# One maximum instruction over the scores of both maps, in place of one for each map

## The edit

The four PSUM banks of the scores become one tensor, cut into the same two parts. The maximum of both maps is one reduction with a view of two rows of 768 (or 256) columns for each partition, giving two results. It waits for the scores of both maps and raises one semaphore, on which both exponentials wait. It stands where the maximum of the first map stood; in pairs 0 to 3 that is ahead of the low parts of the second map's transposes, while the maximum of the second map stood behind them.

```diff
-        sco = [ps("sco0", 1024), ps("sco1", 1024)]
+        scores_ = ps("sco", 2048)
+        sco = [scores_[:, 0:1024], scores_[:, 1024:2048]]
...
             def exp(m, g, k0):
...
-                act.wait_ge(S(f"max{m}"), c.at(f"sc{m}") + 1)
+                act.wait_ge(S("max"), c.at(f"sc{m}") + 1)
...
-            def maximum(m, g, k0):
-                slot = 2 * (g % 2) + m
+            def maxima(g, k0):
+
+                slot = 2 * (g % 2)
                 n = TOK if k0 == 0 else CTX
-                dve.wait_ge(S(f"scored{m}"), c.at(f"sc{m}") + 1)
-                nc.vector.tensor_reduce(NM[:, slot:slot + 1], sco[m][:, 0:n], AX_X, ALU.max, negate=True).then_inc(S(f"max{m}"), 1)
-                c.step(f"sc{m}")
+                for m in range(2):
+                    dve.wait_ge(S(f"scored{m}"), c.at(f"sc{m}") + 1)
+                    c.step(f"sc{m}")
+                both = scores_[:, :].rearrange("p (m k) -> p m k", m=2)[:, :, 0:n]
+                nc.vector.tensor_reduce(NM[:, slot:slot + 2], both, AX_X, ALU.max, negate=True).then_inc(S("max"), 1)
...
-                maximum(0, 0, 0)
-                maximum(1, 0, 0)
+                maxima(0, 0)
                 gqa_probs(0, 0)
                 for g, (j, i, q, k0) in enumerate(items):
                     after = items[g + 1] if g + 1 < len(items) else None
                     turned_lo((l, g, 0), 0 if j < 4 else P * (i % 2), k0)
                     if after:
-                        maximum(0, g + 1, after[3])
+                        maxima(g + 1, after[3])
                     if j < 4:
                         turned_lo((l, g, 1), P, k0)
-                    if after:
-                        maximum(1, g + 1, after[3])
                     if after and after[0] < 4:
                         gqa_probs(g + 1, after[3])
```

## The program it belongs to

```python
def gqa_attend(q, k, v):
    s = jnp.einsum('bqkgd,btkd->bkgqt', q * ATTN_SCALE, k).astype(jnp.float32)
    p = jax.nn.softmax(s, axis=-1).astype(v.dtype)
    return jnp.einsum('bkgqt,btkd->bqkgd', p, v)

def diff_attend(q, k, v, lam):
    s = jnp.einsum('bqhmd,bthmd->bhmqt', q * ATTN_SCALE, k).astype(jnp.float32)
    p = jax.nn.softmax(s, axis=-1)
    w = (p[:, :, 0] - lam * p[:, :, 1]).astype(v.dtype)
    return jnp.einsum('bhqt,bthe->bqhe', w, v)
```

## The kernel as it stood

| what | value |
|---|---|
| time, median of 3 runs | 2730.47 us (2727.69 to 2733.24) |
| profiled execution: its own time | 2733.09 us |
| profiled execution: span | 2731.2 us |
| TensorE busy (matmul) | 2471.4 us, 90% |
| VectorE busy | 1217.0 us, 45% |
| ScalarE busy | 1150.1 us, 42% |
| granted TensorE clock, mean | 0.961 |
| attention of layer 1, 100 to 560 us: TensorE / VectorE / ScalarE busy | 402.47 / 265.94 / 284.90 us |
| attention of layer 2, 1730 to 2045 us: TensorE / VectorE / ScalarE busy | 272.76 / 186.92 / 200.57 us |

### One profiled run, no edit

One profiled execution on the slowest core, in us unless ns is written; L12 is line 12 of the kernel. 1 busy time (PEld: TensorE's weight loads), 2 busy tenths in 40 slices (PEclk: granted clock), 3 DMA queues, 4 the chain that ended last, 5 costly groups with the idle time before them and its releaser, 6 DMA issues.

```text
span 2731.2 us, 34285 instructions
## 1 busy us (share of the span) xinstructions
PE 2471.4 (90%) x13556; PEld 2198.0 (80%) x13556; DVE 1217.0 (45%) x1810; ACT 1150.1 (42%) x2256; POOL 1019.4 (37%) x771
## 2 busy tenths in 40 slices
PE   5989899789988998999999997889978879899998
PEld 2878888689987987999999995777757657688887
DVE  3566555588993233111111125665558962311111
ACT  4565666643334335321331226656653233432322
POOL 1211121068884633543552232111214535444443
PEclk9999999899998998999999998999989989999999
DMA  5100011023332422332332222011102213233332
GB/s 204 54 24 24 32 38 33 12 81 119 115 118 78 158 78 68 110 101 78 108 110 69 61 63 78 24 39 39 39 16 70 81 55 128 77 100 94 100 93 93
DMA packets 62077, 209.02 MB, mean 77 GB/s; under 512 B 7392, under 2 KB 7648, under 8 KB 61664
## 3 DMA queue, kind: packets, MB, share of 16 engines
q1 hardware_dynamic: 61920, 206.84, 24.0%
HBM read 202.62 MB, written 4.19 MB: 76 GB/s over the span
## 4 chain that ended last, share of the span: by engine, by line
PE 45%; DVE 10%; ACT 5%; issue 1%; POOL 0%; ACTq 0%; DVEq 0%
PE acc L479 14%; PE acc L481 14%; PE acc L480 14%; DVE X L1493 5%; ACT M L794 2%; DVE M L1183 2%; DVE RB L1183 1%; PE sco L538 1%; ACT H L794 1%; PE sco L588 1%; PE aux L601 1%; ACT RB L794 1%; DVE NM L1226 1%; ACT WHI L790 1%; ACT R L794 0%
## 5 line engine op out<-in xcount | busy, mean ns | idle before, releaser
L401 POOL TENSOR_TENSOR WLO<-STG,WHI 128x512 fp32r<-128x512 f32 (+1 forms) x760 | 1015.3, 1362 | 1688.8 <-ACT WHI L790 1688.8
L479 PE MATMUL acc<-H,WHI 128*128 128x384 f32 (+2 forms) x2528 | 920.8, 364 | 56.7 <-DVE H L1183 33.2
L480 PE MATMUL acc<-H,WHI 128*128 128x384 f32 (+2 forms) x2528 | 897.5, 355 | 0.0
L481 PE MATMUL acc<-H,WLO 128*128 128x384 f32 (+2 forms) x2528 | 897.1, 355 | 0.0
L790 ACT ACTIVATE WHI<-STG 128x512 fp32r<-128x512 f32 (+1 forms) x760 | 410.3, 591 | 629.6 <-PE acc L481 409.7
L479 PEld LDWEIGHTS acc<-H,WHI 128*128 128x128 f32 x2528 | 483.4, 191 | 113.5 <-issue 43.1
L481 PEld LDWEIGHTS acc<-H,WLO 128*128 128x128 f32 x2528 | 482.4, 191 | 33.9
L480 PEld LDWEIGHTS acc<-H,WHI 128*128 128x128 f32 x2528 | 484.1, 191 | 31.1
L1493 DVE SCALAR_TENSOR_TENSOR X<-U,WDW,X 128x783 f32<-128x783 f32 (+1 forms) x256 | 337.0, 1316 | 14.8 <-ACT X L794 6.9
L479 PE MATMUL acc<-RB,WHI 128*128 128x384 f32 (+1 forms) x816 | 292.2, 358 | 23.0 <-DVE T L1183 11.2
L1183 DVE TENSOR_TENSOR T<-G,acc 128x384 f32<-128x384 f32 (+1 forms) x114 | 68.2, 599 | 529.1 <-PE acc L481 525.4
(11 more groups left out here) (112 smaller groups left out, 2422.2 us busy)
## 6 DMA issues: line engine op xcount, KB each, us to landing
STG<-in_w_fi SPq DMA_DIRECT2D x88, 512.0 KB, 3.5
STG<-in_w_mod SPq DMA_DIRECT2D x80, 512.0 KB, 3.5
STG<-in_w_in SPq DMA_DIRECT2D x52, 512.0 KB, 3.5
STG<-in_w_gate SPq DMA_DIRECT2D x48, 512.0 KB, 3.5
STG<-in_w_fo SPq DMA_DIRECT2D x32, 512.0 KB, 3.5
STG<-in_w_br SPq DMA_DIRECT2D x48, 256.0 KB, 2.6
FIRST<-in_w_mod SPq DMA_DIRECT2D x8, 1024.0 KB, 18.8
STG<-in_w_out SPq DMA_DIRECT2D x16, 512.0 KB, 3.6
```

What stands on the lines that cost most here:

```text
L401: nc.gpsimd.tensor_tensor(WLO[:, s, a:a + w], STG[:, g, a:a + w], WHI[:, s, a:a + w].bitcast(F32), ALU.subtract).then_inc(S("w_split"), 1)
L479: nc.tensor.matmul(dst, lh, rh, start=first, stop=False)
L480: nc.tensor.matmul(dst, lh, rl, start=False, stop=False)
L481: return nc.tensor.matmul(dst, ll, rh, start=False, stop=last)
```

## On the chip

Run time went up by 1.7%.

The changed kernel takes 2778.86 us (median of 4 runs, 2774.84 to 2779.96) against 2729.91 us before it (2727.69 to 2733.24): a ratio of 1.0172, 95% interval 1.0156 to 1.0188. It is slower by 49 us. The profiled execution has a span of 2776.0 us, against 2731.2 us.

The account below looks back on a forecast made before the run. TensorE, the busiest engine, was taken to wait on the chain to normalised probabilities. About 15 us in differential items plus 2 us in grouped-query items made 17 us on 2730.5: 2747 us, range 2735 to 2763.

Parts of the forecast that it names:

- the main mechanism: In differential items the first exponential starts later, and the second and all behind it, which TensorE waits for, move equally.
- The delay of the first exponential: Before the first exponential, the one instruction over both maps adds 0.80 us in a wide item, 0.27 us narrow.
- The differential items' waits: TensorE's waits for normalised probabilities grow in differential items, with nothing to absorb the delay: about 15 us over both layers.
- With about 10 wide and 4 narrow such waits: First layer's differential items: longer TensorE waits cost 8 + 1 us; an estimated 7 wide ones in the second cost 5.5 us.
- so most have slack; I take 2 us over all: Grouped-query items: low parts come 0.8 us later in a wide item, but TensorE rarely waited for them; 2 us in all.
- VectorE's saving: One maximum instruction instead of two saves VectorE about 0.14 us in each of 80 items, some 11 us off the path.

## Review

### Why the prediction was wrong

The forecast was slower, by 17 us, to 2747 us with a range up to 2763 us. The kernel became slower by 49 us, to 2778.86 us. The direction and the main mechanism held; one term of the sum was put at nothing and one was much too small.

- **The delay of the first exponential: right.** It was put at 0.80 us in a wide item. The fused instruction takes 1748 ns where the first of the two took 947 ns, and from the start of the maxima to the first exponential it is 1.79 us where it was 1.00 us. Differential items that ran at the full clock both times grew by just that. For example, the fourth item of head 5 in layer 1, from its first score matmul to that of the next item, went from 7.83 to 8.63 us.
- **The differential items' waits: right in size, the counts a little low.** 15 us were forecast, for 10 wide and 4 narrow waits in layer 1 and 7 wide ones in layer 2. The trace of the kernel before has 13 wide and 1 narrow, and 9 wide. TensorE's waits for the combined probabilities went from 26.5 + 16.9 us in the two layers to 36.5 + 23.8 us, so 16.9 us more; its idle time in the differential stretches grew by 16.6 us.
- **No term for TensorE's clock: the largest miss in this trace.** The step "With about 10 wide and 4 narrow such waits" priced a longer wait as idle time alone. Over the attention stretches, the same matmuls took 17.8 us longer. The granted clock fell from 0.95 to 0.88 in layer 2's differential items, where the busy time grew from 158.37 to 169.67 us. Time at the half clock, 1.2 GHz, in the four stretches went from 57.4 to 104.8 us. At the start of layer 2's attention the link can be seen: without the first exponential's wait for both maxima TensorE's first wait is 3.0 us, and in all four kernels of that kind the clock stays full; with it the wait is 3.9 us, and in all four kernels of that kind the clock falls, during the wait or just behind it, for 3.4 or 6.8 us. That idle time matters was also shown by putting useless matmuls into the waits of differential items: the changed kernel became faster, 2768.5 us, and the kernel before too, 2721.35 us. The Trainium skill, in TensorE: Matmul & The Clock Gate, section "HAM oscillation", says that a long wait throttles the array to half its rate for the work that follows it, and prices this at half the throttled time. By that an estimate for the 47 us more is 24 us. The rows show 17.8 us, and the measurement decides. Part of the time at the half clock is itself a wait: at the start of layer 2's attention, 2.1 of 6.8 us.
- **The grouped-query items: the step "so most have slack; I take 2 us over all" was wrong.** Their stretches became 17 us longer, of which 13.8 us are idle time of TensorE. The forecast inferred slack from how few waits there were (2.8 us in 5 cases). But an item that doesn't wait can still lack 0.8 us of slack. The weighting's waits for the low parts went from 1.3 us in 3 cases to 7.3 us in 9 in layer 1, and from 4.7 to 9.4 us, in 6 cases each, in layer 2. Moving the second maximum ahead of the low parts, with two instructions and two semaphores as before, gave the same waits (7.2 us in 9 cases in layer 1) and cost 12 us by itself (2742.14 us).
- **VectorE's saving: half of what was said.** 11 us were forecast; its busy time fell from 1217.0 to 1211.7 us. Where the two old maxima stood back to back, they took 1.82 us together and not 1.89 us, against 1.76 us for the fused one.

**The main cause.** The one instruction ties the first exponential to the maximum of the second map. Three steps lead from the old kernel to the new one. Moving the second maximum ahead of the low parts costs 12 us (2742.14 us). Making the first exponential wait for it as well, with nothing else altered, costs another 40 us (2782.61 us). Putting one instruction in place of the two then gives 2778.86 us, some 4 us less, though the intervals of the two ratios overlap (1.0176 to 1.0212 and 1.0156 to 1.0188). So the wait is the main cause, the place the second, and fusion itself is not a cause. Most of the wait's cost lies in differential items: with the fused instruction in those alone the kernel takes 2757.45 us, 27 us more than before.

That kernel and the one with the place alone add up to about 40 us of the 49 us. The rest needs both, or the wait in grouped-query items, which neither has. In the traces it is mainly slower matmuls: TensorE's idle time grew by 11.6 us with the place alone and by 21.5 us with the fused instruction in differential items alone, 33.1 us together against 30.4 us in the changed kernel, while its busy time grew by 2.0 us in the two together against 17.8 us.

What stays open: how much of the loss is the clock's. The kernel with two maxima and the added wait has the same span (2775.9 us against 2776.0 us), but there the loss in the four stretches is 34.8 us of idle time and 9.7 us of slower matmuls, not 30.4 and 17.8 us. The last differential stretch ran 46.7 us at the half clock in the changed kernel, 30.7 us in that one, 27.3 us with the fused instruction behind the low parts and 20.5 us with it in differential items alone, though differential items wait alike in all four. So one trace each doesn't fix this number. That the clock is lower is no accident of one trace: its mean over a whole launch was 0.953 to 0.957 in the four launches of the changed kernel and 0.958 to 0.963 in nineteen of the kernel before.

### What to carry to other kernels

A fused instruction that saves a fixed cost on an engine with time to spare can lose more than it saves, if its first result had a consumer that could start while the second was made: here 0.06 to 0.15 us an item saved on VectorE, and 0.8 us added to the chain that TensorE waits for. Slack isn't the absence of a wait in the list; it is the time between a result's arrival and its use, and it must be read from the timeline before a result is moved. Price a longer wait of TensorE with the clock in mind: the added idle time came with 5.8 us of slower matmuls for each 10 us in the changed kernel, with 2.8 us in the one with two maxima and the same wait, and with none where only the order was changed.

### What the runs showed of the hardware

- The same six transposes took 0.88 us behind a wait of 3.00 us, at the full clock, and 1.54 us behind a wait of 3.88 us, during which the granted clock had fallen to half.
- Useless matmuls in TensorE's waits made a kernel faster. With 128 of them ahead of the waits of 18 items, the kernel before went to a ratio of 0.9965 (0.9953 to 0.9977).
- Two reductions of 947 ns each, one straight after the other on VectorE, took 1.82 us together, 0.07 us less than their sum.
